# An eight-core encoder block on Trainium2: the first gate and up chunks taken together, contraction outermost

**Profile.** The page is one execution under the profiler, slowest core; times in us unless marked ns, Lnnn a source line. Parts: engine busy times, 40 slices in busy tenths (PEclk is TensorE's granted clock), DMA queues, the critical chain, the costliest instruction groups (busy, mean ns, idle before and its releaser), DMA issues.

```text
span 614.8 us, 7172 instructions; the slowest of 8 cores (607.0 to 614.8 us)
## 1 busy us (share of the span) xinstructions
PE 584.5 (95%) x3082; PEld 452.9 (74%) x3082; DVE 255.8 (42%) x283; ACT 181.1 (29%) x224; POOL 60.4 (10%) x47
## 2 busy tenths in 40 slices
PE   3899999999999999999999999996999998899996
PEld 2688888888888888888888888575895467766632
DVE  4863535254333224425336534588643223212201
ACT  3642313223112112313115323535534332300010
POOL 4100000000000000000000001098003800000000
PEclk9999999999999999999999999997999998899999
DMA  8951323122333321312113336983819999999993
GB/s 205 322 190 69 136 70 102 52 65 90 102 138 111 113 118 69 138 43 85 44 58 113 138 136 196 323 306 101 286 57 261 291 277 345 340 337 313 330 337 129
DMA packets 17888, 106.63 MB, mean 173 GB/s; under 512 B 2368, under 2 KB 2880, under 8 KB 7360
## 3 DMA queue, kind: packets, MB, share of 16 engines
q1 hardware_dynamic: 16992, 103.39, 51.9%
q10 hardware_dynamic: 864, 2.78, 1.5%
HBM read 105.90 MB, written 0.26 MB: 173 GB/s over the span
## 4 chain that ended last, share of the span: by engine, by line
PE 86%; DMA 6%; DVE 4%; ACT 1%; SPq 1%; issue 1%; DVEq 0%; ACTq 0%
PE ps_b L1337 13%; PE ps_a L354 9%; PE ps_a L356 9%; PE ps_a L355 9%; PE ps_b L354 7%; PE ps_b L356 7%; PE ps_b L355 6%; DMA raw<-stream 6%; PE ps_d L356 4%; PE ps_d L354 4%; PE ps_d L355 4%; PE ps_d L1357 3%; PE ps_c L356 3%; PE ps_c L354 3%; PE ps_c L355 3%; DVE w_lo L860 1%
## 5 line engine op out<-in xcount | busy, mean ns | idle before, releaser
L860 DVE TENSOR_TENSOR w_lo<-raw,w_hi 128x2048 fp32r<-128x2048 f32 (+4 forms) x48 | 92.2, 1930 | 12.7 <-ACT w_hi L529 12.7
L529 ACT ACTIVATE w_hi<-raw 128x2048 fp32r<-128x2048 f32 (+4 forms) x48 | 75.7, 1585 | 52.6 <-PE ps_d L356 24.5
L354 PE MATMUL ps_a<-x_hi,w_hi 128*128 128x512 f32 x192 | 76.3, 397 | 11.3 <-DVE x_lo L877 11.3
L355 PE MATMUL ps_a<-x_lo,w_hi 128*128 128x512 f32 x192 | 75.7, 394 | 0.0
L356 PE MATMUL ps_a<-x_hi,w_lo 128*128 128x512 f32 x192 | 75.5, 393 | 0.0
L354 PE MATMUL ps_b<-x_hi,w_hi 128*128 128x512 f32 x176 | 69.0, 392 | 0.5 <-DVE w_lo L860 0.5
L355 PE MATMUL ps_b<-x_lo,w_hi 128*128 128x512 f32 x176 | 68.5, 389 | 0.0
L356 PE MATMUL ps_b<-x_hi,w_lo 128*128 128x512 f32 x176 | 68.5, 389 | 0.0
L1337 PE MATMUL ps_b<-raw,scaled 128*64 128x256 f32 (+1 forms) x400 | 51.9, 409 | 0.0
L354 PEld LDWEIGHTS ps_a<-x_hi,w_hi 128*128 128x128 f32 x192 | 36.6, 191 | 19.5 <-issue 11.9
L860 DVE TENSOR_TENSOR up_t<-ps_b,row_factor 128x1024 f32<-128x1024 f32 x11 | 13.5, 1225 | 76.5 <-PE ps_b L356 76.5
(11 more groups left out here) (212 smaller groups left out, 960.7 us busy)
## 6 DMA issues: line engine op xcount, KB each, us to landing
raw<-stream SPq DMA_DIRECT2D x80, 1024.0 KB, 16.9
raw<-stream SPq DMA_DIRECT2D x8, 768.0 KB, 4.9
raw<-stream SPq DMA_DIRECT2D x8, 640.0 KB, 4.2
raw<-stream SPq DMA_DIRECT2D x8, 512.0 KB, 24.5
h<-xT SPq DMA_DIRECT2D x4, 512.0 KB, 10.8
raw<-stream SPq DMA_DIRECT2D x4, 256.0 KB, 9.2
mem_early<-memT ACTq DMA_DIRECT2D x1, 1024.0 KB, 19.9
mem<-memT ACTq DMA_DIRECT2D x1, 1024.0 KB, 10.6
```

The costliest lines, as they stand in the source:

```text
L354: nc.tensor.matmul(out, a[0], b[0], start=start, stop=False)
L355: nc.tensor.matmul(out, a[0], b[1], start=False, stop=False)
L529: return nc.scalar.activation(out, in_, ACT.Copy, scale=scale)
L860: return nc.vector.tensor_tensor(out, a, b, op)
```

**Starting point.**

- device time, 3 runs: median 616.97 us (615.36 to 617.08)
- the profiled execution: 616.61 us
- its span on the slowest core (core 2): 614.8 us, so 1.8 us lie outside the span
- spans of the eight cores: 607.0 to 614.8 us
- PE busy, VectorE busy, ScalarE busy, POOL busy (core 2): 584.5, 255.8, 181.1, 60.4 us
- weights and inputs moved per core: 106.63 MB

**Computes.**

```python
h = h + 0.5 * swiglu(rmsnorm(h, g_ffn1), w1_gate, w1_up, w1_down)      # d_ff = 2816
n = rmsnorm(h, g_mix); p = n @ w_in                                    # q, k, v, fourier, two gates
h = h + (sigmoid(gate_f) * y_fourier + sigmoid(gate_a) * y_attention) @ w_out
h = h + memory_cross_attention(rmsnorm(h, g_cross), rmsnorm(mem, g_mem), w_cq, w_ck, w_cv, w_co)
h = h + 0.5 * swiglu(rmsnorm(h, g_ffn2), w2_gate, w2_up, w2_down)
out = rmsnorm(h, g_final)
# rmsnorm(x, g) = x * rsqrt(mean(x*x) + 1e-6) * g ; swiglu = (silu(x@w_gate) * (x@w_up)) @ w_down
```

**Patch.** The changed kernel loads quarter by quarter three things instead of two: a quarter of chunk 0, two tiles of `h`, a quarter of chunk 1. ScalarE and VectorE make the parts of chunk 1 by quarters too. PE takes chunks 0 and 1 together (`first_pair_by_k`): for each `k` the six matmuls of the gate, then the six of the up. The statistic's matmul stands between the halves of chunk 2, the gate of pair 1; so that pair 1 need not wait for the factor of pair 0, it gets banks of its own (`ps_c`, `ps_d`), and pair 2 waits for the reading of pair 0. All eight squares are made on ScalarE and added by VectorE; POOL has no part in it.

```diff
+        SUM_STEPS = [0, D_TILES + 1, 2 * (D_TILES + 1)]
+        def gate_bank(j):
+            return ps_c if j == 1 else ps_a
+        def up_bank(j):
+            return ps_d if j == 1 else ps_b
@@ SP
                 sp.dma_start(h[:, 2 * p:2 * p + 2, :], xT[:, 2 * p:2 * p + 2, :]).then_inc(x_loaded[p], 16)
-            load(1)
+                sp.dma_start(raw[1][:, s], stream[1, :, s]).then_inc(second_loaded[p], 16)
             load(2)
+            load(3)
@@ POOL
-            pool.wait_ge(S["consts_set"], 4)
-            for n, d in enumerate(POOL_TILES):
...
-                    tt(pool_sum[:, :], pool_sum[:, :], pool_square[:, :], ALU.add).then_inc(S["pool_summed"], 1)
@@ ScalarE
                 high(d, G_FFN1, (x_loaded[d // 2], 16))
-            made[0] = 1
-            hi_through(1)
-            for d in NORM_TILES[0]:
+                if d % 2 == 0:
+                    act.wait_ge(second_loaded[q], 16)
+                    copy(w_hi[1][:, s], raw[1][:, s]).then_inc(second_hi if q < 3 else S["hi_made"], 1)
+            made[0] = 2
+            for d in range(D_TILES):
                 square(d, 0, (x_loaded[d // 2], 16))
-            hi_through(2)
+                if d == 3:
+                    hi_through(2)
+            hi_through(3)
@@ VectorE
                 low(d, 0, G_FFN1)
-            made[0] = 1
-            lo_through(1)
-            for d in NORM_TILES[0]:
+                if d % 2 == 0:
+                    dve.wait_ge(*((second_hi, q + 1) if q < 3 else (S["hi_made"], 2)))
+                    minus(w_lo[1][:, s], raw[1][:, s], w_hi[1][:, s]).then_inc(second_lo if q < 3 else S["lo_made"], 1)
+            made[0] = 2
+            for d in range(D_TILES):
                 add_squares(d, 0)
-            dve.wait_ge(S["pool_summed"], len(POOL_TILES))
-            dve.wait_ge(S["n_summed"], SUM_STEPS[1] - 1)
-            tt(square_sum[:, :], square_sum[:, :], pool_sum[:, :], ALU.add).then_inc(S["n_summed"], 1)
-            lo_through(2)
+                if d == 3:
+                    lo_through(2)
+            lo_through(3)
             norm_half(0)
...
-                    tt(gate_t[:, :, :], ps_a[:, :, :], rf, ALU.mult).then_inc(S["gate_out"], 1)
+                    tt(gate_t[:, :, :], gate_bank(j)[:, :, :], rf, ALU.mult).then_inc(S["gate_out"], 1)
...
-                    tt(up_t[:, :, :], ps_b[:, :, :], rf, ALU.mult).then_inc(S["up_out"], 1)
+                    tt(up_t[:, :, :], up_bank(j)[:, :, :], rf, ALU.mult).then_inc(S["up_out"], 1)
@@ PE
+            def first_pair_by_k():
+                for k in range(D_TILES):
+                    pe.wait_ge(*((first_lo, k // 2 + 1) if k < 6 else lo_ready(0)))
+                    pe.wait_ge(S["n_lo"], k + 1)
+                    for m in range(2):
+                        last = product(ps_a[:, m, :], weight(0, k, m), x_part(k), k == 0, k == D_TILES - 1)
...
+                    pe.wait_ge(*((second_lo, k // 2 + 1) if k < 6 else lo_ready(1)))
+                    for m in range(2):
+                        last = product(ps_b[:, m, :], weight(1, k, m), x_part(k), k == 0, k == D_TILES - 1)
...
                     if j == 0:
-                        project_new(ps_a, c, 0)
-                        project(ps_b, c + 1, lambda: sum_rows(0))
+                        first_pair_by_k()
+                    elif j == 1:
+                        project(ps_c, c, lambda: sum_rows(0))
+                        project(ps_d, c + 1, lambda: pe.wait_ge(S["n_neg_half"], 1))
                     else:
-                        pe.wait_ge(S["gate_out"], j)
+                        pe.wait_ge(S["gate_out"], j - (j == 2))
                         project(ps_a, c)
-                        pe.wait_ge(S["up_out"], j)
+                        pe.wait_ge(S["up_out"], j - (j == 2))
                         project(ps_b, c + 1)
+                if half == 0:
+                    pe.wait_ge(S["up_out"], 2)
```

More of the change, by code:

```diff
@@ L273, in encoder_block @@
         ps_a, ps_b, ps_c, ps_d = (ctx.enter_context(nc.psum_tensor(f"ps_{c}", [P, 2, BANK], F32)) for c in "abcd")
-        stat_bank = ps_c[:, 0, :]
+        stat_banks = ps_d[:, 1, :], ps_c[:, 0, :]
         rf_turn_bank = ps_c[:, 1, :]
@@ L293, in encoder_block @@
         first_loaded = [sem(f"first_loaded{i}") for i in range(4)]
-        first_hi, first_lo = sem("first_hi"), sem("first_lo")
+        second_loaded = [sem(f"second_loaded{i}") for i in range(4)]
+        first_hi, first_lo, second_hi, second_lo = (sem(n) for n in ("first_hi", "first_lo", "second_hi", "second_lo"))
         S = {n: sem(n) for n in (
@@ L376, in encoder_block @@
         PAIR_OF = {"gf": 0, "ga": 1}
-        POOL_TILES = range(4)
-        NORM_TILES = [range(len(POOL_TILES), D_TILES), range(D_TILES)]
-        SQUARES = sum(len(tiles) for tiles in NORM_TILES)
-        SUM_STEPS = [0, len(NORM_TILES[0]) + 2, len(NORM_TILES[0]) + 2 + 1 + D_TILES]
+        SUM_STEPS = [0, D_TILES + 1, 2 * (D_TILES + 1)]
[3 more added lines that the diff above has]
+            return ps_d if j == 1 else ps_b
         block = ctx.enter_context(nc.Block())
@@ L410, in _ @@
             sp.dma_start(head_gain[:, 0:2], head_gains).then_inc(S["consts_loaded"], 16)
-            for c in range(3, N_CHUNKS):
+            for c in range(4, N_CHUNKS):
                 load(c)
@@ L903, in norm_half @@
                 dve.wait_ge(S["n_stat"], n + 1)
-                half_mean(neg_half[:, :], stat_bank, D_MODEL).then_inc(S["n_neg_half"], 1)
+                half_mean(neg_half[:, :], stat_banks[n], D_MODEL).then_inc(S["n_neg_half"], 1)
             def norm_factor(n):
@@ L1264, in sum_rows @@
                 pe.wait_ge(S["n_summed"], SUM_STEPS[n + 1])
-                nc.tensor.matmul(stat_bank, ones[:, :], square_sum[:, :], start=True, stop=True).then_inc(S["n_stat"], 1)
+                nc.tensor.matmul(stat_banks[n], ones[:, :], square_sum[:, :], start=True, stop=True).then_inc(S["n_stat"], 1)
             def project(out, c, between=None):
@@ L1274, in project, with project_new @@
                 last.then_inc(S["chunk_used"], 1)
-            def project_new(out, c, n):
+            def first_pair_by_k():
                 for k in range(D_TILES):
-                    pe.wait_ge(*((first_lo, k // 2 + 1) if c == 0 and k < 6 else lo_ready(c)))
-                    pe.wait_ge(S["n_lo"], D_TILES * n + k + 1)
+                    pe.wait_ge(*((first_lo, k // 2 + 1) if k < 6 else lo_ready(0)))
+                    pe.wait_ge(S["n_lo"], k + 1)
+                    for m in range(2):
+                        last = product(ps_a[:, m, :], weight(0, k, m), x_part(k), k == 0, k == D_TILES - 1)
+                    if k == D_TILES - 1:
+                        last.then_inc(S["chunk_used"], 1)
+                    pe.wait_ge(*((second_lo, k // 2 + 1) if k < 6 else lo_ready(1)))
+                    for m in range(2):
+                        last = product(ps_b[:, m, :], weight(1, k, m), x_part(k), k == 0, k == D_TILES - 1)
+                    if k == D_TILES - 1:
+                        last.then_inc(S["chunk_used"], 1)
+            def project_new(out, c):
+                pe.wait_ge(*lo_ready(c))
+                for k in range(D_TILES):
+                    pe.wait_ge(S["n_lo"], D_TILES + k + 1)
                     for m in range(2):
@@ L1284, in project_new @@
                         last.then_inc(S["chunk_used"], 1)
-                    if n == 1 and k == 5:
+                    if k == 5:
                         sum_rows(1)
@@ L1321, in _ @@
             pe.wait_ge(S["gate_out"], FF_PAIRS)
-            project_new(ps_a, FIRST["k"], 1)
+            project_new(ps_a, FIRST["k"])
             def piece(u, i, ready=()):
```

33 lines of the change are left out of this document (11 added, 22 removed).

**Outcome.** Run time went down by 0.6%.

The changed kernel took 612.47 us (median of 6 runs, 612.12 to 613.97), against 617.03 for the kernel before on the same chip. That 617.03 is the median of six runs, of which two fell in a slower state of the chip (635 us, lower granted clock); such runs are left out of every comparison in this document, and the other four have 616.17. The ratio is 0.994 [0.9927, 0.9954]: 3.7 us or 0.6% faster, between 2.8 and 4.5. The forecast was 614.4, 2.6 us faster.

What follows compares the result with a forecast made beforehand. PE was taken to bound the kernel, its loss being the holes in chunk 0 and before chunk 1. Closing them gave 2.6 us, all other terms nothing: 616.97 - 2.6 = 614.4 us, range 612.5 to 616.9.

Steps and rivals of the forecast that it cites:

- PE's two holes: PE's waits inside chunk 0 (1.6 us) and in front of chunk 1; removing them was to give the 2.6 us.
- Its own 2.6: Core 2's gain at the end of pair 1, where pair 2 begins: 59.1 us before, 56.6 after.
- I take the whole 2.6: From pair 2 to the program's end: the saturated weight stream moves with PE, so all 2.6 us arrive.
- the case of the whole gain: Whole program: the full gain arrives, 1.9 to 4.2 us, time 612.8 to 615.1; 66 in 100.
- Does the data keep up: Start, chunks 0 and 1: each quarter is ready before PE needs it, the last by 27.5 against 28.5; no cost.
- No hole over 0.3 us before the third chunk: Sign in PE's timeline at the start: no longer wait before chunk 2, which begins at about 33.9 on core 2.
- ready by about 29.5: Before pair 1: chunk 2's parts, made after four squares, are ready then, against PE's need at 33.9.
- Cover 8 us: First norm: squares run from some 22.5 to 31 us, the statistic is asked for at 39.3; no cost.
- The margin of 2.5 us on VectorE: Before pair 2: chunk 4's low part is ready at 54.1, PE asks at 56.6; no cost.
- part of it is lost: Rival at the start or final stream: slow matmuls or the shared stream cut the gain to 0.4 to 1.7; 25 in 100.
- Slower, because chunk 4's low part is late: Rival before pair 2: VectorE's low part comes over 7 us later than worked out, time 619; 6 in 100.
- the fill binds: Rival at the start: small transfers land last at 30, PE waits 3.5 us, time 617; counted within the 25 in 100.

Runs made afterwards that it cites:

- first pair of executions: The kernel before and the changed kernel, unedited, on the first chip; the second pair is both once more on another chip. Ratios 0.994 and 0.9956.
- its repeat: The kernel before, run once more on another chip with no edit, for a second trace: ratio 1.0002, 614.7 us.
- experiment 1: The kernel before without GpSimd's squares of tiles 0 to 3, which are left out of the sum: ratio 1.0011.
- experiment 3: The changed kernel with the statistic's matmul after chunk 2 instead of in its middle, 5.44 us later: ratio 1.0003.
- experiment 5: The changed kernel with 22 warm-up matmuls on constants, and SP holding back chunk 4 and later loads until chunk 0 is released: ratio 0.996.
- experiment 4: The changed kernel with 22 extra matmuls on constants before PE's first wait, to warm PE up: ratio 0.9947.
- 7: The changed kernel with chunk 0, then chunk 1, in quarters, not interleaved, plus 22 warm-up matmuls on constants: ratio 0.995.
- experiment 6: The changed kernel with chunk 0 in quarters with `h`, then chunk 1 in quarters, multiplied one after the other, not interleaved: ratio 0.995.
- Experiment 8: The changed kernel with the statistic's matmul ahead of chunk 2, as before the change: ratio 0.9994.
- (2): The changed kernel with the squares of tiles 0 to 3 on GpSimd again: ratio 0.9934.

**Why the prediction was right, and where it missed.**

**Bound and mechanism: right.** PE's two holes were the loss, both are gone on core 2, and the time went down with them. From its first matmul at full pace on, core 2 follows the working in each step: statistic 5.44 after chunk 2 begins (5.4), `neg_half` 1.06 after it (1.1), `gate_t` 4.70 after it (4.7), pair 2 22.67 after chunk 2 (22.7).

**The size: right at pair 2, too small at the end.** "Its own 2.6" is the gain at the start of pair 2. Measured there as the mean of the cores it is 2.3 in the first pair of executions and 2.7 in the second. That the number fits so well is partly luck. On core 2, from which it was taken, it was 1.57, since that core started 1.35 us later. And the same formula over all eight cores of the execution before, each with its own full pace and slow starts, gives 3.5, 2.3, 2.6, 3.5, 3.4, 2.7, 1.6 and 3.9, a mean of 2.9. Most of the 0.6 between 2.9 and 2.3 is the start itself: PE reached full pace (the first start-to-start under 0.3 us) at a mean of 14.23 instead of 13.55, with one slow start more, which gives back 0.2. As far as these executions show that is chance: in the second one of the changed kernel it was 12.67.

The term that was mis-sized is the last one, "I take the whole 2.6" from pair 2 to the end. The device time gained 3.7 and 2.7 us, the mean core's span 2.9 and 4.3. Of the 1.9 us between the forecast 614.4 and the measured 612.47, 1.1 is this larger gain. The other 0.8 is the level from which it was subtracted: 616.97 was the median of three runs, 616.17 that of the four above. 612.47 is at the lower edge of the stated range, and just under the 612.8 to which the case of the whole gain reached.

**One to one to the end: it held into the second norm, and then more came.** These are means over the cores. At the second norm's `neg_half` the gain is what it was at pair 2, 2.3 us in the first pair of executions and 2.7 in the second. At the last GpSimd product of the head norms it is 2.8 and 3.6, at the first `silu` of the second feed-forward 2.3 and 3.7, at the end 2.9 and 4.3. The prediction had 2.6 all the way. So 0.6 and 0.9 us are won in the stage of the head norms. It takes 36.9 to 37.1 us in before, its repeat and experiment 1, and 35.5 to 36.3 in the changed kernel and its variants without a warm start, among them experiment 3, whose pair 2 is as late as before (58.7). With a warm start (4, 5, 7) it takes 36.7 to 37.4. So a late start does not by itself make the stage long. Within the stage, neighbouring cores differ. In each of the twelve pairs of neighbours of before, its repeat and experiment 1, the core that came later needed about 38.1 us, the other 35.1 to 36.6. Core 0 of before, pair 2 at 60.17, VectorE and GpSimd:

```profile
384.91 0.69 DVE L891 TENSOR_SCALAR neg_half<-ps_c 128x512 f32<-128x512 f32 x1 [5.39 <-PE ps_c L1265]
...
399.38 4.17 POOL L421 TENSOR_TENSOR mem_sq<-mem_early 128x2048 f32<-128x2048 f32 x1 [18.96 <-DMA mem_early<-memT]
...
423.06 2.14 POOL L421 TENSOR_TENSOR kq<-head_c,head_b 128x512 f32<-128x512 f32 x1
```

Its neighbour, core 1, pair 2 at 57.37:

```profile
382.11 0.69 DVE L891 TENSOR_SCALAR neg_half<-ps_c 128x512 f32<-128x512 f32 x1 [5.39 <-PE ps_c L1265]
...
393.37 3.60 POOL L421 TENSOR_TENSOR mem_sq<-mem_early 128x2048 f32<-128x2048 f32 x1 [15.74 <-DMA mem_early<-memT]
...
417.42 2.14 POOL L421 TENSOR_TENSOR kq<-head_c,head_b 128x512 f32<-128x512 f32 x1
```

From `neg_half` to the last product core 0 takes 38.15 us, core 1 35.31: core 0 waits 3.2 us longer for `mem_early`. Why the changed kernel's cores lose less in this stage stays open. That they are closer together is no answer, since experiment 5 has them closest and the longest stage.

**Does the data keep up: mostly.** No core waited for its last quarter. "No hole over 0.3 us before the third chunk" missed on two cores of the first execution of the changed kernel, by little (0.4 on core 3 at its first up matmul, 0.6 on core 6), and on three of the second, by up to 1.3 before chunk 2. The waits before chunk 2 come from a step of the prediction: "ready by about 29.5" for chunk 2's parts was reckoned from the fast landing of the last quarter alone, while the bound for the quarter itself took both. Core 2 had them at 30.1; core 6, where ScalarE could take up the last quarter only at 24.76, at 33.1. By the fit of the Trainium skill, DMA: Bandwidth & Descriptors, section on the anatomy of one DMA, the prediction had an estimated 27.1 for the last quarter. The trace has it in by 21.84 on core 2 and by 24.76 on core 6, the latest of the eight, so it came sooner than with one fixed cost after another; on one core of experiment 4 it was in at 27.66, past that estimate.

**Squares: nothing, but for a smaller cover.** "Cover 8 us" was 7.2 on core 2 and 2.6 on core 6, where the last addition ends at 36.13 and the statistic stands at 38.77. Experiment 8 shows what it costs where the cover is gone. That they leave GpSimd, for which the prediction took no gain, is worth nothing alone (1) nor in the changed kernel (2). Quarters in the order of experiment 6 with the squares still on GpSimd were not tried.

**The margin of 2.5 us on VectorE: 3.0 to 3.2**, by experiment 3 and by the trace of core 2. What the prediction lacked there is the second price of a long wait, the matmuls at half pace behind it: "Every microsecond beyond the margin of 2.5 holds PE by one" is too little where the wait gets long, by about 1.5 us on six of the eight cores of experiment 3.

**Rivals.** Of "part of it is lost", the late full pace happened on some cores, and is most of the 0.6 above. The saturated stretch gave nothing back. "Slower, because chunk 4's low part is late" and "the fill binds" did not happen, but are the two walls: experiment 3 reaches the one, experiments 4 and 7 the other.

**What to carry to other kernels.**

When an engine waits for a large operand at the start, cut that operand, so that work begins with its first part; here the order in which PE then took the parts made no difference (experiment 6). A reduction that is needed late should stand where its inputs have cover on the core whose data comes last, and its users must still be fed in time: half a chunk either way cost all that was won (3 and 8). Price such a change over all cores, with their late landings, not over the slowest of one execution. And price a long wait of PE twice: in this kernel the longest ones brought slow matmuls behind them, and that made experiments 1, 3, 4 and 7 worse than the waits alone would have.
